# Full 128 by 128 products, merged blocks turned with queries and keys, and one logarithm and exponential for two norms

**Profiler page.** One profiled execution on the slowest core, in us unless ns is written; L12 is line 12 of the kernel. 1 busy time (PEld: TensorE's weight loads), 2 busy tenths in 40 slices (PEclk: granted clock), 3 DMA queues, 4 the chain that ended last, 5 costly groups with the idle time before them and its releaser, 6 DMA issues. The chain is left out here.

```text
span 2448.6 us, 60210 instructions; the slowest of 8 cores (2427.7 to 2448.6 us)
## 1 busy us (share of the span) xinstructions
PE 2214.1 (90%) x16706; PEld 1311.3 (54%) x16706; DVE 1454.0 (59%) x3998; ACT 1393.7 (57%) x3386; POOL 924.3 (38%) x1784
## 2 busy tenths in 40 slices
PE   2258999899999999999999999999879999999998
PEld 2113665566565566566666655655534555555444
DVE  4326766676765776776676676676244544444464
ACT  6524876677776777777777777777543111111164
POOL 1225455455554545555555554544200000000036
PEclk9998999999999999999999999999899999999999
DMA  8553336535535634543643542642592222232013
GB/s 264 196 126 85 83 85 106 82 67 115 95 72 91 103 78 101 96 84 88 115 81 82 107 85 68 112 90 54 66 194 60 43 40 38 31 48 30 1 45 118
DMA packets 203876, 215.77 MB, mean 88 GB/s; under 512 B 79200, under 2 KB 139872, under 8 KB 203424
## 3 DMA queue, kind: packets, MB, share of 16 engines
q0 software_dynamic: 113744, 82.13, 25.2%
q1 hardware_dynamic: 89808, 129.80, 17.7%
HBM read 248.65 MB, written 36.70 MB: 117 GB/s over the span
## 5 line engine op out<-in xcount | busy, mean ns | idle before, releaser
L616 PE MATMUL psum<-W,hT 128*128 128x512 bf16 (+1 forms) x3200 | 925.6, 380 | 70.7 <-DMA W<-w_in 36.1
L784 ACT ACTIVATE PT<-psum 128x512 bf16<-128x512 f32 (+1 forms) x1184 | 677.9, 586 | 201.2 <-PE psum L681 171.1
L708 PE MATMUL psum<-V,PT 128*128 128x129 bf16 x4352 | 430.6, 221 | 3.0 <-ACT PT L784 2.6
L681 PE MATMUL psum<-QTz,KT 128*128 128x256 bf16 x2176 | 422.3, 276 | 0.0
L708 PEld LDWEIGHTS psum<-V,PT 128*128 128x128 bf16 x4352 | 326.1, 99 | 175.8 <-issue 16.0
L616 PEld LDWEIGHTS psum<-W,hT 128*128 128x128 bf16 x3200 | 275.5, 99 | 147.4 <-issue 96.6
L1537 ACT ACTIVATE sgC<-psum 128x436 bf16<-128x436 f32 (+1 forms) x110 | 58.7, 534 | 397.0 <-PE psum L1448 397.0
L681 PEld LDWEIGHTS psum<-QTz,KT 128*128 128x128 bf16 x2176 | 182.2, 98 | 147.3 <-issue 5.4
L1598 DVE TENSOR_TENSOR x<-psum,x 128x1024 f32<-128x1024 f32 x136 | 166.4, 1224 | 89.7 <-PE psum L1462 88.4
L1071 POOL TENSOR_TENSOR rt<-z,sinT 128x192 f32<-128x192 f32 (+1 forms) x136 | 92.6, 681 | 256.8 <-ACT Eg L771 252.5
L1462 PE MATMUL psum<-Wd,actT 128*128 128x512 bf16 x748 | 181.6, 381 | 4.3 <-DVE x L1598 4.3
(11 more groups left out here) (156 smaller groups left out, 3724.9 us busy)
## 6 DMA issues: line engine op xcount, KB each, us to landing
hT<-hT_scr SPq DMA_DIRECT2D x128, 512.0 KB, 4.1
W<-w_in POOLq DMA_DIRECT2D x32, 512.0 KB, 6.4
KcT<-ckT POOLq DMA_DIRECT2D x64, 256.0 KB, 5.8
Vc<-cvp POOLq DMA_DIRECT2D x64, 256.0 KB, 7.6
xt<-x_own SPq DMA_DIRECT2D x17, 512.0 KB, 5.5
k_own<-kf SPq DMA_DIRECT2D x136, 64.0 KB, 1.6
v_own<-zy SPq DMA_DIRECT2D x136, 64.0 KB, 1.8
xtc<-x_own SPq DMA_DIRECT2D x17, 512.0 KB, 6.8
```

What stands on the lines that cost most here:

```text
L616: mm = e.matmul(bank(b, 0, w), lhsT=hT[:, u % HT_SLOTS, 1 if kind == "O" else 0, kt, :], rhs=W[:, h % 2, kt, c0:c0 + w], start=(kt == 0), ...
L681: mm = e.matmul(bank(b, k * 256, (k + 1) * 256), lhsT=KT[:, h % 2, 2 * g + k, :], rhs=queries, start=(k == 1 or g < i), stop=True, skip_gr ...
L708: mm = e.matmul(bank(ob, m * 129, (m + 1) * 129), lhsT=PT[:, n % 4, k * 256 + m * 128:k * 256 + (m + 1) * 128], rhs=V[:, h % 2, 2 * g + k, ...
L784: e.activation(out=PT[rows, n % 4, 0:w], in_=psum[rows, b * 512:b * 512 + w], func=AF.Exp, scale=0.125).then_inc(exp_done, 1)
```

**Timings so far.**

| | us |
|---|---|
| median of the runs | 2440.45 |
| time of the profiled execution | 2450.12 |
| its span, slowest core (core 3) | 2448.6 |
| spans of all cores | 2427.7 to 2448.6 |
| mean granted TensorE clock, core 3 | 0.977 |
| busy, whole span: PE / DVE / ACT / POOL | 2214.1 / 1454.0 / 1393.7 / 924.3 |

**Task.**

```
h   = RMSNorm(x);  z = h @ w_in       # qa ka va | qr kr vr g_ret | gate_a gate_r
qa, ka = rmsnorm(64 wide halves)      # two softmax maps per head
o_a = rmsnorm(softmax(q1 k1) v - lam * softmax(q2 k2) v)   # chunk-causal, 64
o_r = rmsnorm(retention(rotary(qr), rotary(kr), vr)) * silu(g_ret)
x   = x + (sigmoid(gate_a) * o_a + sigmoid(gate_r) * o_r) @ w_o
x   = x + SwiGLU(RMSNorm(x));  x = x + sigmoid(RMSNorm(x) @ w_pg) * (p @ w_ple)
```

**Modification.** Products that used a part of the array now use all of it. `rot` gets four rows of 256 columns, and a rotated operand is a window of 128 columns from column 64 j, so that rows 64 to 127 of a turned pair come from its neighbour and are multiplied by zeros (`trT`, `Sbf`, `s0b` become 128 rows, cleared once by GpSimd). The mask row becomes a 128-row operand with one live row. The own-keys tile of a stream uses all 128 keys with a bias of -30000 for those of other streams (`smask`), and stream weights `PT` are written at an offset of 32 columns per stream, so that a window of 128 columns puts the stream's queries in its own rows of the sum. Only the four products with the streams' own states keep a tile of 32 columns; the product with `AT` beside them becomes one in place of four.

A step's T takes up to three due merged blocks along, from column 640 of the bank; TM items stay only behind the last step. X runs in one piece ahead of T, and Y in one piece behind it. The retention output is multiplied by its decay as it is read from PSUM, its sum is written with the factor 0.5 as the seventh column of `ss`, and one logarithm and one exponential of 7 columns serve the keys of step u and the retention of step u - 3. Three of the six gain transfers go, the transfer of `tri` moves to GpSimd's queue.

```
     part("O", 2, 3)
-    part("X", 0, 1)
-    if t == SAMP:
-        part("X", 2, 3)
+    part("X", 0, 1, 2, 3)
     if 1 <= u <= NSTEP:
         items.append((("T",) + divmod(u - 1, NOWN), 640))
...
-    part("Y", 0)
-    items.append((("TM",), 0))
-    part("Y", 1, 2)
-    items.append((("TM",), 0))
-    part("Y", 3)
-    items.append((("TM",), 0))
+    part("Y", 0, 1, 2, 3)
+    if u > NSTEP:
+        items.append((("TM",), 0))
...
-TURN_MAX = 4
+TURN_MAX = 3
...
+    def rotated(u, j):
+        return rot[:, u % 4, 64 * j:64 * j + 128]
+    def scale_slot(u):
+        return slot(u - 3, R_RING) if u >= 3 else R_RING - 3 + u
...
+            def turn_blocks(blocks, c0):
+                mm = None
+                for k, block_ in enumerate(blocks):
+                    q.wait_ge(mixb_done, MERGE[block_] + 1)
+                    mm = e.transpose(out=pT[:, c0 + k * 128:c0 + (k + 1) * 128], in_=mixb[:, MERGE[block_] % MERGE_RING, :], identity=ident[:, :])
+                return mm
...
                 for j in range(2):
-                    mm = e.transpose(out=pT[0:64, (3 + j) * 128:(4 + j) * 128], in_=rot[:, u % 4, j, :], identity=ident[:, :])
+                    mm = e.transpose(out=pT[:, (3 + j) * 128:(4 + j) * 128], in_=rotated(u, j), identity=ident[:, :])
+                mm = turn_blocks(TURNS[h, t], 640) or mm
...
-                            e.matmul(pM, lhsT=rot[:, (u - 1) % 4, 1, :], rhs=vrp[:, (u - 1) % 4, 0, :], start=True, stop=False)
-                        e.matmul(pM, lhsT=rot[:, u % 4, 2, :], rhs=vrp[:, u % 4, 1, :], start=(t == 0), stop=True)
+                            e.matmul(pM, lhsT=rotated(u - 1, 1), rhs=vrp[:, (u - 1) % 4, 0, :], start=True, stop=False)
+                        e.matmul(pM, lhsT=rotated(u, 2), rhs=vrp[:, u % 4, 1, :], start=(t == 0), stop=True)
...
-                        e.matmul(... lhsT=mrow[0:1, 0:128], rhs=mrow[0:1, 128:256] ...)
+                        e.matmul(... lhsT=mrow[:, 0:128], rhs=mrow[:, 128:256] ...)
...
+            def scales(u):
+                n = 7 if u >= 3 else 6
+                if u < NSTEP:
+                    q.wait_ge(ss_done, u + 1)
+                    q.wait_ge(kn_done, u - SCALE_RING + 1)
+                q.wait_ge(ssr_done, u - 2)
                 q.wait_ge(rs_done, u)
                 e.activation(out=lns[:, 0:n], in_=ss[:, 0:n], func=AF.Ln, scale=1.0 / 64, bias=epsT[:, :]).then_inc(lns_done, 1)
                 q.wait_ge(lns_done, u + 1)
+                if u >= 3 and before(u - 3, R_RING):
+                    q.wait_ge(mixb_done, MERGE[before(u - 3, R_RING)] + 1)
+                e.activation(out=rs[:, scale_slot(u), 0:n], in_=lns[:, 0:n], func=AF.Exp, scale=-0.5).then_inc(rs_done, 1)
...
+            e.memset(rot[:, :, :], 0.0).then_inc(rot_set, 1)
+            e.memset(trT[:, :, :, :], 0.0)
+            e.memset(Sbf[:, :, :], 0.0)
+            e.memset(s0b[:, :, :], 0.0)
+            e.memset(PT[:, :, :], 0.0)
             e.memset(QT[:, :, :, :], 0.0).then_inc(pads_set, 1)
```

More of the change, by code:

```diff
@@ L121, in tensor_order, with due_blocks, turn_merged @@
 def tensor_order():
-    order, merged, now = [], [], 0
-    def turn_merged():
+    order, merged, turns, now = [], [], {}, 0
+    def due_blocks():
         nonlocal now
         due = tuple(block for at, block in merged if at <= now)[:TURN_MAX]
+        now += 128 * len(due)
+        del merged[:len(due)]
+        return due
+    def turn_merged():
+        due = due_blocks()
         if due:
-            now += 128 * len(due)
             order.append((now, ("TM", due)))
-            del merged[:len(due)]
     def put(item, cols):
@@ L137, in put @@
         now += cols
+        if item[0] == "T":
+            turns[item[1:]] = due_blocks()
         order.append((now, item))
@@ L165, in tensor_order @@
         turn_merged()
-    return order
+    return order, turns
 FOLLOW = {"O": (("Oe", 0.1),),
@@ L232 @@
 BLOCK_END = count_up(ORDER, ("E",))
-TURNED = {block: item for item in TENSOR if item[0] == "TM" for block in item[1]}
+TURNED = {block: item for item in TENSOR if item[0] in ("T", "TM") for block in (TURNS[item[1:]] if item[0] == "T" else item[1])}
 def fill_no(kind, h, t):
@@ L277, in check_order @@
         assert at["T", h, t] < at[("S",) + (("P", h, t, 0) if t < SAMP else ("C", h, 0, 0))], ("S", h, t)
-        assert done[("RN",) + divmod(u + 1, NOWN)] < done["MX", h, t] and done["G", h, t] < done["MX", h, t], ("MX", h, t)
+        assert done[("N",) + divmod(u + 3, NOWN) if u + 3 < NSTEP else ("RN",) + divmod(u + 1, NOWN)] < done["MX", h, t] and done["G", h, t] < done["MX", h, t], ("MX", h, t)
 check_order()
@@ L575, in sync_engine @@
                 e.dma_start(out=dst, in_=src).then_inc(consts_in, 16)
-            for j in range(6):
-                e.dma_start(out=G[:, j, :], in_=bc_rows((g_q if j < 2 else g_k).tensor, 0, 64)).then_inc(consts_in, 16)
+            for j in range(3):
+                e.dma_start(out=G[:, j, :], in_=bc_rows((g_k if j else g_q).tensor, 0, 64)).then_inc(consts_in, 16)
             for u in range(NSTEP):
@@ L654, in retention @@
                     else:
+                        e.matmul(pOR, lhsT=AT[:, v % 2, :], rhs=vrp[:, v % 4, 0, :], start=True, stop=False, skip_group_check=True)
                         for s in range(4):
                             own = slice(32 * s, 32 * s + 32)
[L657 to L660, removed]
+                            mm = e.matmul(pOR[own, :], lhsT=trT[:, v % 3, 0, own], rhs=s0b[:, s, :], start=False, stop=(s == 3),
+                                          skip_group_check=True, tile_position=(0, 32 * s))
                 mm.then_inc(x_filled, 1)
@@ L665, in stream_states @@
                 hold_shared(("MS", h))
-                e.matmul(pMS, lhsT=rot[:, u % 4, 1, :], rhs=vrs[:, :, :].rearrange("p s c -> p (s c)"), start=True, stop=True).then_inc(
+                e.matmul(pMS, lhsT=rotated(u, 1), rhs=vrs[:, :, :].rearrange("p s c -> p (s c)"), start=True, stop=True).then_inc(
                     x_filled, 1)
@@ L677, in scores @@
                     if g == i:
-                        e.matmul(bank(b, 0, 256).rearrange("p (m q) -> p m q", m=2)[:, :, 0:64], lhsT=mrow[0:1, 0:128],
-                                 rhs=mrow[0:1, 128:256].rearrange("p (m q) -> p m q", m=2), start=True, stop=False, skip_group_check=True)
+                        e.matmul(bank(b, 0, 256).rearrange("p (m q) -> p m q", m=2)[:, :, 0:64], lhsT=mrow[:, 0:128],
+                                 rhs=mrow[:, 128:256].rearrange("p (m q) -> p m q", m=2), start=True, stop=False, skip_group_check=True)
                     for k in range(2):
@@ L691, in scores @@
                     else:
-                        mm = e.matmul(psum[s:s + 32, b * 512:b * 512 + 64], lhsT=KT[:, h % 2, 32, s:s + 32], rhs=queries, start=True,
-                                      stop=True, tile_position=(0, s))
+                        mm = e.matmul(bank(b, 0, 64), lhsT=KT[:, h % 2, 32, :], rhs=queries, start=True, stop=True)
                 mm.then_inc(s_filled, 1)
@@ L716, in weigh @@
                         for m in range(2):
[L717 to L725, removed]
+                            mm = e.matmul(bank(ob, m * 129, (m + 1) * 129), lhsT=PT[:, n % 4, k * 64 + m * 32:k * 64 + m * 32 + 128],
+                                          rhs=Vc[:, i % 2, k, 0:129] if g == 0 else V[:, h % 2, 32, 0:129],
+                                          start=(g == 0 and k == 0 and m == 0), stop=(g == i % 2 and k == 7 * (1 - g) and m == 1),
+                                          skip_group_check=True)
                 mm.then_inc(pv_done, 1)
             def turn_mix(blocks):
-                q.wait_ge(mixb_done, MERGE[blocks[-1]] + 1)
                 hold_shared(("TM", blocks))
-                for k, block_ in enumerate(blocks):
-                    mm = e.transpose(out=pT[:, k * 128:(k + 1) * 128], in_=mixb[:, MERGE[block_] % MERGE_RING, :], identity=ident[:, :])
-                mm.then_inc(x_filled, 1)
+                turn_blocks(blocks, 0).then_inc(x_filled, 1)
             q.wait_ge(mrow_in, 16)
+            q.wait_ge(pads_set, 1)
             for item in TENSOR:
@@ L782, in weights @@
                 q.wait_ge(pv_done, n - 3)
[L783 to L789, removed]
+                q.wait_ge(pads_set, 1)
+                s = 32 * (i // 2)
+                if kind == "P":
+                    e.activation(out=PT[:, n % 4, 0:w], in_=bank(b, 0, w), func=AF.Exp, scale=0.125).then_inc(exp_done, 1)
+                elif g == 0:
+                    e.activation(out=PT[:, n % 4, s:s + w], in_=bank(b, 0, w), func=AF.Exp, scale=0.125).then_inc(exp_done, 1)
+                else:
+                    q.wait_ge(consts_in, 16 * 15)
+                    e.activation(out=PT[:, n % 4, s:s + w], in_=bank(b, 0, w), func=AF.Exp, scale=0.125,
+                                 bias=smask[:, i // 2:i // 2 + 1]).then_inc(exp_done, 1)
+            def scales(u):
```

(33 more changed lines are left out.)

97 lines of the change are left out of this document (50 added, 47 removed).

**After the run.** Change in run time: -4.3%.

The changed kernel has a median of 2336.36 us, against 2440.81 us of the kernel before in the same runs; the ratio is 0.957, with a 95% interval of 0.955 to 0.959. The forecast was 2287 us with a range of 2252 to 2345. The sign came as forecast, and so did what was said of the pauses; the gain was about 104 us where 153 were expected, because the waits grew by more than was allowed for. One of the four executions of each kernel ran slow, 2579.70 us after and 2531.66 before; the medians are of all four, the ratio leaves these two out.

What follows compares the result with a forecast made beforehand. TensorE, with next to no free time, was taken as the bound; 2450.1 - 151 - 25 - 2 + 12 + 12 = 2296 us for the profiled execution, 2287 us for the median, with an 8 in 10 range of 2252 to 2345.

Steps and rivals of the forecast that it cites:

- The sign: Whole kernel: faster by more than the measurable 0.2%, 5 us, with a chance of 0.94; slower 0.04.
- the pauses: TensorE's queue: 0.098 us lost at each border of shapes, 1480 borders falling to 16, a gain of 143.5 us.
- the waits: PE's waits in shorter steps: +12 us for `hT` (bounds 0 and 28), +12 us for exponentials (0 to 30).
- parts 1 and 2: TensorE: full-size products gain 151 us; merged blocks turned with T gain 25 of 30 us of waits.

**What to carry to other kernels.**

Read the distance between starts of neighbouring products, by shape, before asking anything else of a TensorE that seems full: a pause of 0.1 us at each change of shape is in no list of waits, and 1490 of them were 6% of the time. When you price such a gain, list for every queue behind TensorE the places where the work just fits, and shorten the step on paper: the waits of the next ones grow by more than the share by which the step shrinks, and here they took 60 us of the attention stretch, against some 177 us gained in parts 1 and 2. When an item is moved, follow it on each engine's queue, and ask what now stands directly behind its evictions.

**What the hardware showed that I had not expected.**

The four products with the streams' own states still have 32 columns each, one beside the other in the array, and no other product between them any more. They start together. The group of PE in the changed kernel (count, busy us, mean ns):

```profile
L675 PE MATMUL psum<-s0b,trT 128*32 128x128 bf16 x32 | 1.9, 230 | 0.0
```

32 products with a mean of 230 ns are busy for only 1.9 us in total, 8 groups of 0.24 us: four cost as much as one. One of the groups, in the timeline of PE:

```profile
525.21 0.22 PE L672 MATMUL psum<-vrp,AT 128*128 128x128 bf16 x1
525.36 0.24 PE L675 MATMUL psum<-s0b,trT 128*32 128x128 bf16 x4
525.53 0.39 PE L697 MATMUL psum<-QTz,KT 128*128 128x256 bf16 x2
```

The sixteen stream products of the kernel before, all on one tile, stood 0.057 us apart. The Trainium skill, "TensorEngine Tiling (Array Packing)", section "Theoretical Speedup", gives up to four times the speed where a dimension is 32 or less. The rows of these groups agree with it, four products in the time of one, when the tiles differ and stand side by side. The kernel before had none of this, since its order never put them so. At each such group two pauses remain, into the small shape and out of it: 525.36 - 525.21 = 0.15 and 525.53 - 525.36 = 0.17 us, where 128 columns cost 0.056. That is 8 x 2 x 0.098 = 1.6 us in all by the price of a border taken from the earlier trace rows.
